# First supertile of a gated two-branch block: one batch for the mean squares, table work shared and re-placed, residual rows and input blocks in other idle buffers

## The diff under test

The first supertile:

- The eight blocks of squares are summed into one buffer by seven adds of VectorE, and TensorE reduces that one buffer (8 products of 128 by 128 with one column) where it reduced four. ScalarE no longer waits for TensorE between squares. The row of roots is spread over partitions in two halves.
- VectorE builds input tables 0 and 1 ahead of the normalized input, around the roots; tables 2 and 3 follow behind V blocks 1 and 2.
- GpSimd runs the first five doublings of `EC`, `ES` ahead of the roots, the sixth behind them, and the last one in six parts, five of them behind V blocks 0 to 4.
- TensorE's transposes of the input tables (`first_states`) and ScalarE's copies of them go from V to the first eight tiles of U; the eight `s5_in` steps follow at odd U tiles and at ZA tiles 0, 2, 4, 6.
- Output tables 2 and 3 go from VectorE to GpSimd; 0 and 1 are both built ahead of AD. The short kernels follow at AD tiles 0 to 2 (before 1, 3, 5, 7), and the four `s5_out` steps at tiles 7, 9, 11, 13 (before 12, 13, 14, 15).

Every supertile: residual rows 4 to 7 go into `gusz` (free once AD has read it) and no longer wait for the output of rows 0 to 3; blocks 4 to 6 of `xT` go into `hsh` and `s5`; only block 7 waits for a block to be read. Around the `ub` transfers, the ring loads are reordered.

```diff
+    xs_ = xq + [hsh[:, 8 * i:8 * i + 8, :, :].rearrange("p q r c -> p (q r c)").bitcast(F32) for i in range(2)] + [s5[:, 4:6, :].rearrange("p a b -> p (a b)")]
+    xs_ = xs_ + [xs_[0]]
+    rows = [xin[C][:] for C in range(4)] + [gusz[:, 2 * i:2 * i + 2, :].rearrange("p k t -> p (k t)").bitcast(F32) for i in range(4)]
...
             ub_write(st, 0)
-            next_w(0)
             ub_write(st, 1)
             ub_read(st, 0)
+            if st > 0:
+                next_p(34)
             ub_write(st, 2)
             ub_read(st, 1)
-            next_w(1)
+            if st > 0:
+                next_p(35)
             ub_write(st, 3)
             ub_read(st, 2)
+            next_w(0)
             ub_read(st, 3)
+            next_w(1)
             if nxt:
                 for C in range(4):
                     if st > 0:
-                        e.wait_ge(o_os, 8 * st - 3 + C)
+                        e.wait_ge(o_os, 8 * st - 7 + C)
...
+                for k in (4, 5):
+                    e.wait_ge(p_s5, 4 * st + 2 * k - 6)
+                    load_xT(st + 1, k)
+                e.wait_ge(o_cy, 8 * (st + 1))
+                load_xT(st + 1, 6)
...
-            for i in range(26, 32):
-                next_w(i)
-            for C in range(4):
-                if nxt:
-                    e.wait_ge(d_xn, 8 * (st + 1) + C + 1)
-                    load_xT(st + 1, 4 + C)
-                if C > 0:
-                    e.wait_ge(o_os, 8 * st + C)
-                    load_x(st, 3 + C, 0)
-            e.wait_ge(o_os, 8 * st + 4)
-            load_x(st, 7, 0)
-            for i in range(32, 36):
+            for C in range(4, 8):
+                if C == 4:
+                    e.wait_ge(p_ad, 16 * (st + 1))
+                load_row(st, C)
+                next_w(22 + C)
+            next_w(30)
+            next_w(31)
+            if nxt:
+                e.wait_ge(d_xn, 8 * (st + 1) + 1)
+                load_xT(st + 1, 7)
+            for i in range(32, 34 if nxt else 36):
                 next_w(i)
...
-        for j in range(4):
-            e.wait_ge(d_ad, j + 1)
-            for c in range(8):
-                i = e.matmul(bank(0)[:, c:c + 1], lhsT=SQ[:, (0, 2, 1, 3)[j], 128 * c:128 * c + 128], rhs=ONE[1][:, 0:1],
-                             start=(j == 0 and c == 0), stop=(j == 3), skip_group_check=True)
-            i.then_inc(p_sum, 1)
+        e.wait_ge(d_ad, 7)
+        for c in range(8):
+            i = e.matmul(bank(0)[:, c:c + 1], lhsT=SQ[:, 0, 128 * c:128 * c + 128], rhs=ONE[1][:, 0:1],
+                         start=(c == 0), stop=True, skip_group_check=True)
+        i.then_inc(p_sum, 1)
...
-                    elif C >= 4:
-                        first_states(2 * C - 8)
-                        first_states(2 * C - 7)
...
-                if i in (0, 3, 6, 9, 12, 15):
-                    s5_in(st, i // 3 if st == 0 else 2 + i // 3)
+                if st == 0 and i < 8:
+                    first_states(i)
+                elif st == 0 and i % 2 == 1:
+                    s5_in(st, (i - 9) // 2)
+                elif st > 0 and i in (0, 3, 6, 9, 12, 15):
+                    s5_in(st, 2 + i // 3)
...
-                if st == 0 and i in (1, 3, 5, 7):
-                    first_kernels(i // 2)
+                if st == 0 and i < 3:
+                    if i == 0:
+                        first_kernels(0)
+                    first_kernels(i + 1)
...
+        def add_squares(k):
+            e.wait_ge(a_s0, k + 1)
+            if k > 1:
+                e.wait_ge(d_ad, k - 1)
+            e.tensor_tensor(out=SQ[:, 0, :], in0=SQ[:, 0, :], in1=SQ[:, SQS[k], :], op=ALU.add).then_inc(d_ad, 1)
...
-        e.wait_ge(p_sum, 4)
+        input_table(0)
+        e.wait_ge(p_sum, 1)
         ts(ss8[:], bank(0)[:, 0:8], EPS, None, ALU.add, ALU.bypass)
         marks["ms"] = n_tab[0]
+        input_table(1)
         for k in range(8):
             xn(0, k)
-        input_table(0)
...
-                if st == 0 and i < 6:
-                    output_table(1 + i // 2, i % 2)
-                elif st == 0 and i == 7:
+                if st == 0 and i == 3:
                     kernel_rows()
...
+        for n in (1, 2, 4, 8, 16):
+            for part in range(6):
+                angle_step(n, part)
+        e.wait_ge(d_tab, marks["ms"])
+        e.tensor_tensor(out=rs8[:], in0=ss8[:], in1=mhalf[:].to_broadcast([128, 8]), op=ALU.pow).then_inc(o_r0, 1)
+        for gp in range(4, 8):
+            cast_w(gp)
+        for part in range(6):
+            angle_step(32, part)
+        angle_step(64, 0)
...
+                if st == 0 and C < 5:
+                    angle_step(64, C + 1)
...
+                if st == 0 and i < 12:
+                    output_table(2, i - 10)
+                elif st == 0:
+                    if i == 12 and nxt:
+                        e.wait_ge(a_sq, 8)
+                    output_table(3, i - 12)
...
-    LAG = (2, 4)
-    S5OUT = ((1, 4, 7, 10), (12, 13, 14, 15))
+    LAG = (2, 6)
+    S5OUT = ((1, 4, 7, 10), (7, 9, 11, 13))
```

More of the change, by code:

```diff
@@ L120, in build_program @@
     WM = s5[:, 0:2, :].rearrange("p a (h t) -> p (a h) t", t=128)
-    VF = [xin[T][:].rearrange("p (q r n c) -> p q r n c", q=4, r=2, n=8) for T in range(4)]
+    VF = [a.rearrange("p (q r n c) -> p q r n c", q=4, r=2, n=8) for a in (xin[0][:], xin[1][:], rs_bc[:], xin[3][:])]
     psA = es.enter_context(nc.psum_tensor("psA", [128, 8 * 512], F32))
@@ L128, in build_program @@
     q_xin = [sem("q_xin%d" % i) for i in range(4)]
-    q_xq = [sem("q_xq%d" % i) for i in range(4)]
+    q_xq = [sem("q_xq%d" % i) for i in range(7)]
+    q_row = [sem("q_row%d" % i) for i in range(4)]
     q_ubw = [sem("q_ubw%d" % i) for i in range(4)]
@@ L135, in build_program @@
     q_cast = [sem("q_cast%d" % i) for i in range(NR)]
-    q_wb = [sem("q_wb%d" % i) for i in range(NBLK)]
+    q_wb = [sem("q_wb%d" % i) for i in range(NR)]
     q_out = [sem("q_out%d" % i) for i in range(2)]
@@ L144, in build_program @@
         sem("d_" + n) for n in "tab ad xn bn mv rot gi scan za sp gu ya tq ty yb or".split()]
-    (o_tab, o_r0, o_ms, o_rs, o_mv, o_mvr, o_car, o_ua, o_hc, o_hs, o_cy, o_yb, o_os, o_or, o_st) = [
-        sem("o_" + n) for n in "tab r0 ms rs mv mvr car ua hc hs cy yb os or st".split()]
+    (o_tab, o_vt, o_r0, o_ms, o_rs, o_mv, o_mvr, o_car, o_ua, o_hc, o_hs, o_cy, o_yb, o_os, o_or, o_st) = [
+        sem("o_" + n) for n in "tab vt r0 ms rs mv mvr car ua hc hs cy yb os or st".split()]
     def blk_free(st, i):
@@ L161, in landed, with written @@
         return (q_cast if is_cast(gp) else q_ring)[gp % NR], 16 * n
+    def written(gp):
+        n = sum(g // NBLK == keep_until(g % NBLK) for g in range(gp % NR, gp + 1, NR))
+        return q_wb[gp % NR], 16 * n
     def wait_slot(e, gp):
@@ L168, in wait_slot, with load_x, load_row @@
             if (gp - NR) // NBLK == keep_until((gp - NR) % NBLK):
-                e.wait_ge(q_wb[(gp - NR) % NBLK], 16)
+                e.wait_ge(*written(gp - NR))
     marks = {}
     def sync(e):
-        def load_x(st, C, n):
+        def load_x(st, C):
             e.dma_start(out=xin[C % 4][:], in_=x_d[st * ST + 128 * C:st * ST + 128 * C + 128, :]).then_inc(q_xin[C % 4], 16)
+        def load_row(st, C):
+            e.dma_start(out=rows[C], in_=x_d[st * ST + 128 * C:st * ST + 128 * C + 128, :]).then_inc((q_xin + q_row)[C], 16)
         def load_xT(st, k):
-            e.dma_start(out=xq[k % 4], in_=xT_d[st, :, k, :]).then_inc(q_xq[k % 4], 16)
+            e.dma_start(out=xs_[k], in_=xT_d[st, :, k, :]).then_inc(q_xq[k % 7], 16)
         def load_w(gp):
@@ L356, in tensor @@
                          skip_group_check=True)
-        i.then_inc(p_sum, 1)
+            if c % 4 == 3:
+                i.then_inc(p_sum, 1)
         def first_spatial():
@@ L383, in first_kernels @@
                 e.wait_ge(a_zb, 8)
-            e.wait_ge(d_tab, marks["V", T])
+            if T < 2:
+                e.wait_ge(d_tab, marks["V", T])
+            else:
+                e.wait_ge(o_vt, 2 * (T - 1))
             for s in range(4):
@@ L437, in s5_out @@
                     e.wait_ge(a_vv, 8)
+                    e.wait_ge(o_vt, 4)
             else:
@@ L517, in tensor @@
                 tile(gp("ZA", ct // 2), 128 * (ct % 2), 256, 8, xh(h), (0, 1, 4, 5)[i % 4], p_za)
-                if st == 0 and i in (0, 2):
-                    s5_in(st, 6 + i // 2)
+                if st == 0 and i in (0, 2, 4, 6):
+                    s5_in(st, 4 + i // 2)
                 if i >= LAG[st == 0]:
@@ L616, in scalar @@
                 e.wait_ge(q_xin[k - 4], 16)
-                e.wait_ge(p_sum, 1 + (k - 4) // 2)
+                e.wait_ge(d_ad, k - 3)
             e.activation(out=SQ[:, SQS[k], :], in_=(xq[k] if k < 4 else xin[k - 4][:]), func=AF.Square).then_inc(a_s0, 1)
-        e.wait_ge(p_sum, 5)
-        e.activation(out=rs_bc[:], in_=pair(1), func=AF.Copy).then_inc(a_s0, 1)
+        for h in range(2):
```

(78 more changed lines are left out.)

55 lines of the change are left out of this document (29 added, 26 removed).

## The program it belongs to

```python
xn   = x * rsqrt(mean(x*x, -1) + EPS) * norm_gain
proj = xn @ w_in               # 1024 -> 7168: u_a, v_a, z_a (1024 each), x_b, z_b (512 each), g_a, g_b (1024 each)

# branch A: layernorm of gelu(v), mixed over positions in chunks of 128, per head of 8
v   = layernorm(gelu(v_a), a_ln_gain, a_ln_bias)
mix = einsum('hts,bcshd->bcthd', tril(a_spatial), v) + a_spatial_bias
y_a = (gelu(u_a) * mix * silu(z_a)) @ w_a_down

# branch B: 32 groups of 16 channels, 64 complex states each: h_t = Abar h_{t-1} + Bbar u_t
y_b = Re(C h) + d_skip * x_b                 # Abar, Bbar from lambda, log_dt, B
p, q = split(gelu(y_b) @ w_glu)
y_b = (p * sigmoid(q) * silu(z_b)) @ w_b_down

h   = x + (sigmoid(g_a) * y_a + sigmoid(g_b) * y_b) @ w_out
out = h * rsqrt(mean(h*h, -1) + EPS) * final_gain
```

## Baseline

| before | |
|---|---|
| three runs, us | 2321.98, 2554.49, 2606.12 (median 2554.49) |
| profiled execution, us | 2347.11 |
| its span on the slowest core, us | 2345.6 (cores 2280.3 to 2345.6) |
| TensorE busy (matmuls) | 2170.2 us, 93% of the span |
| VectorE, ScalarE, GpSimd busy | 1155.9, 823.4, 813.0 us |
| DMA | 343.11 MB, mean 146 GB/s |

### Its profile

The page is one execution under the profiler, slowest core; times in us unless marked ns, Lnnn a source line. Parts: engine busy times, 40 slices in busy tenths (PEclk is TensorE's granted clock), DMA queues, the critical chain, the costliest instruction groups (busy, mean ns, idle before and its releaser), DMA issues.

```text
span 2345.6 us, 36801 instructions; the slowest of 8 cores (2280.3 to 2345.6 us)
## 1 busy us (share of the span) xinstructions
PE 2170.2 (93%) x11200; PEld 1006.6 (43%) x11200; DVE 1155.9 (49%) x1854; ACT 823.4 (35%) x1250; POOL 813.0 (35%) x1097
## 2 busy tenths in 40 slices
PE   4689949799798999999999999999999999999995
PEld 3334424344343444444444444434444444444442
DVE  5638404385143842558134842559134852559132
ACT  2333212353124532254224532254224532253223
POOL 2734001572015701265015701265015711165015
PEclk9868879899899999999999999999999999999998
DMA  6735556774868548473437425373537426362413
GB/s 146 144 70 110 78 118 151 225 197 105 153 148 256 165 88 211 140 236 109 135 118 253 151 77 180 123 241 100 144 117 239 157 67 195 115 215 67 144 55 108
DMA packets 172236, 343.11 MB, mean 146 GB/s; under 512 B 89104, under 2 KB 89104, under 8 KB 172048
## 3 DMA queue, kind: packets, MB, share of 16 engines
q1 hardware_dynamic: 152464, 269.45, 38.2%
q0 software_dynamic: 19584, 71.31, 14.1%
HBM read 308.98 MB, written 69.48 MB: 161 GB/s over the span
## 4 chain that ended last, share of the span: by engine, by line
PE 68%; DMA 10%; POOL 7%; DVE 7%; issue 5%; ACT 2%; SPq 1%; DVEq 0%; POOLq 0%; ACTq 0%
PE psA L397 58%; PE psA L408 6%; DMA y<-s 5%; POOL s L1116 4%; DMA gyd<-ub 2%; PE psA L507 1%; DMA U<-ubd 1%; POOL s L1163 1%; DVE bn L985 1%; ACT vn L660 1%; DMA U<-gyd 1%; DVE xin L1075 1%; PE psA L426 1%; DVE s L957 1%; PE psA L448 1%
## 5 line engine op out<-in xcount | busy, mean ns | idle before, releaser
L397 PE MATMUL psA<-xnT,ring 128*128 128x512 bf16 x5056 | 1188.3, 385 | 7.4 <-DVE xnT L924 4.8
L397 PEld LDWEIGHTS psA<-xnT,ring 128*128 128x128 bf16 x5056 | 487.1, 99 | 581.9 <-issue 70.4
L1042 DVE SCALAR_TENSOR_TENSOR vn<-th,psA 128x512 bf16<-128x512 bf16 x128 | 88.1, 688 | 425.2 <-PE psA L397 425.2
L408 PE MATMUL psA<-ring,xnT 128*128 128x512 bf16 x1024 | 244.8, 400 | 29.6 <-ACT vn L660 18.0
L397 PE MATMUL psA<-gusz,ring 128*128 128x512 bf16 x1024 | 243.4, 382 | 0.0
L1233 POOL TENSOR_TENSOR szb<-tq,szb 128x512 bf16<-128x512 bf16 x64 | 73.7, 1152 | 470.7 <-DVE tq L1055 470.7
L408 PE MATMUL psA<-ring,vn 128*128 128x512 bf16 x1024 | 222.3, 379 | 0.0
L985 DVE BATCH_NORM_STATS2 bn<-psA 128x6 f32<-128x512 f32 x128 | 82.6, 687 | 186.2 <-ACT psA L665 185.4
L1065 DVE SCALAR_TENSOR_TENSOR tq<-th,psA 128x512 bf16<-128x512 bf16 x128 | 88.0, 687 | 174.3 <-PE psA L397 168.1
L408 PEld LDWEIGHTS psA<-ring,xnT 128*128 128x128 bf16 x1024 | 102.4, 102 | 163.4 <-issue 60.7
L707 ACT ACTIVATE th<-psA 128x512 bf16<-128x512 f32 x128 | 76.5, 598 | 273.0 <-PE psA L397 273.0
(11 more groups left out here) (131 smaller groups left out, 2280.5 us busy)
## 6 DMA issues: line engine op xcount, KB each, us to landing
ring<-wsc SPq DMA_DIRECT2D x216, 512.0 KB, 4.7
xin<-x SPq DMA_DIRECT2D x120, 512.0 KB, 5.4
ring<-wf POOLq DMA_DIRECT2D x72, 512.0 KB, 8.1
y<-s POOLq DMA_DIRECT2D x64, 512.0 KB, 6.8
wsc<-ring SPq DMA_DIRECT2D x36, 512.0 KB, 6.7
ub<-xT SPq DMA_DIRECT2D x30, 512.0 KB, 7.8
U<-xT SPq DMA_DIRECT2D x30, 512.0 KB, 6.2
ubd<-ub SPq DMA_DIRECT2D x32, 256.0 KB, 5.7
```

The lines of the kernel that those rows point to most:

```text
L397: i = e.matmul(bank(bk), lhsT=ring[slot][:, step * k + o:step * k + o + 128], rhs=rhs(k), start=(k == 0), stop=(k == nk - 1))
L408: i = e.matmul(bank(2 * pr + hf), lhsT=src[:, k, 128 * C:128 * C + 128], rhs=ring[slot][:, o:o + 512], start=(k == 0), stop=(k == 7))
L1042: e.scalar_tensor_tensor(out=yag[:, ct, 512 * h:512 * h + 512], in0=th[:, i % 4, :], scalar=1.0, in1=bank((6, 7, 2, 3)[i % 4]), op0=ALU.ad ...
```

## Forecast, written ahead of the run

The prediction took TensorE, busy for 93% of the span, to bound the kernel. It summed 17 (V) + 19 (GLU's wait) + 8 (second supertile and boundary) - 4 (start) = 40 us, from 2322 to 2282 us, range 2248 to 2320 us.

## Measured

Faster: a run takes 1.3% less time than it did.

The kernel after takes 2297.05 us (median of four runs, 2292.16 to 2297.45). Its ratio to the kernel before is 0.9868, 95% interval 0.9852 to 0.9884: 1.3% faster, some 30 us. Runs of before above 2330 us were disturbed and are left out of this comparison; the profiled execution of before was a milder case, in which cores 2 and 3 had about 120 us at 0.81 of full clock in the first supertile, so the rows of core 3 ahead of the prediction show that stage longer than most cores had it.

The account below looks back on a forecast made before the run.

Parts of the forecast that it names:

- Behind 917 us there is little to win: Later supertiles: TensorE's listed waits are only some 17 us in more than 1,400, so earlier rows and blocks gain little.
- 8 us for the second supertile and the boundary: Second supertile: its 14.5 us wait for GLU's input shrinks as fewer row loads collide; 8 us gained with the boundary.
- The first supertile decides: First supertile: most of the gain arises here, with 17 us in V, 19 us at GLU and 4 us lost at the start.
- The start: Start of the first supertile: three more adds and input table 0 delay it, fewer reductions give back 3 us; 4 us lost.
- V was to give 17 us net: V, first supertile: waits for the normalized block, state copies and cast weights shrink; 17 of 24 us remain after losses elsewhere.
- The 6.1 us for the short kernel stay: First supertile: TensorE's 6.1 us wait for the short kernel is unchanged, as it and its reader both move by five pairs.
- GLU's wait was to give 19 of 26.7 us: End of the first supertile: branch B's last step and its transfers come earlier, cutting TensorE's 26.7 us wait by 19 us.
- The way to the other side: First supertile: VectorE's and GpSimd's tables hold up AD, V's savings return in U, start 8 us later; about 2330 us.

## Looking back

### Why the prediction was wrong in its reasons

The prediction said 2282 us from 2322 us, a gain of 1.7%, with 2248 to 2320 us as range. Measured were 2297.05 us and 1.3%, inside the range. But the sum was made of the wrong parts: it counted 32 us for the first supertile, which lost some 8 us, and nothing for supertiles 3 to 8, which gave 24 us. That the two errors offset each other far enough to end inside the range was luck.

**The main cause.** The gain comes from the end of each later supertile. With only the rows, the input blocks and the ring loads changed the kernel took 2283.1 us, ratio 0.9833; with only the first supertile reworked it took 2326.7 us, ratio 1.0023. Supertiles 3 to 8 together went from 1590.0 to 1565.6 us. The mechanism: row loads waited for output rows, block loads for VectorE's reads, and both stood in one queue, so VectorE's last residual add started 7.5 us behind the end of WO, the closing product (0.2 us after). ScalarE's copies of `ub` therefore came 11.0 us behind WO and not 7.7, and TensorE then waited in V, the second projection, for the `ub` transfers and the normalization: 14.6 us behind 917 us in the median core, 1.9 us after. Putting either the rows or the blocks back alone left supertiles 3 to 8 at 1567.0 and 1565.8 us, so one side is enough when the ring loads are in their new order; the new order alone gave 5.9 us.

**"Behind 917 us there is little to win"** failed. The number was right, 17 us of listed waits, but it was set aside because it is small against 1,400 us, when the forecast gain was only 40 us. Those waits went almost wholly (1.6 us left), about 15 us, from supertiles 4 to 8. The third gave 9 us more: on core 4 it had one wait of 6.5 us for the `ub` transfers, and TensorE's granted clock was 0.85 and 0.90 of full in the two stretches of 14 us from 682 us on, against 1.00 after.

**8 us for the second supertile and the boundary** were right in size: the second supertile gave 5 us in the median core and 9 us on the four slower cores, which set the time. The wait for GLU's input that the term was read from hardly moved on the slowest core (14.5 us before, 14.3 us after); the wait for cast weights fell there from 4.5 to 1.9 us and on core 4 from 9.5 to 0.4 us.

**"The first supertile decides"**, with 32 us net, failed: the rework costs 9 us there (GB, the last projection, starts at 327.9 us with the loads changed alone, at 336.9 us with both). Term by term, medians of the eight cores, these two kernels compared:

- The start was to lose 4 us. TensorE's first projection starts at 63.7 us and not 52.2, so 11.5 us were lost. On core 4 it is 10.9 us, which split so: the adds of squares take 4.1 us more (9.0 for 4.9 us), VectorE's 28 other `TENSOR_TENSOR` operations among them 4.1 us more, and the reading of the sums stands 2.3 us longer behind input table 0. The three added adds were counted; that the work among them gets slower was not. It gets slower beside GpSimd's doublings, which now run there: the 20 operations that start before these end, at 40.1 us, take 7.9 us for 3.8 us, the 8 behind them 3.0 us in both kernels. With both input tables moved behind the normalized input, the first projection started 2.4 us earlier.
- V was to give 17 us net. V itself fell from 65.7 to 41.9 us, and the stretch from its end to AD, the down projection of branch A, grew from 88.8 to 98.4 us, which leaves 14 us. This part was nearly right: moving the first state transposes behind V moved the first rotation to U's tenth tile, VectorE stood 18 us for it, and then its chain of rotations made TensorE wait.
- "The 6.1 us for the short kernel stay" failed, and cost most. The prediction had maker and reader move up together. But the output tables made TensorE wait 8.9 us at the first tiles of AD, so the kernel rows went out at 251.2 us for 255.6, only 4 us earlier, while their reader had moved up five pairs of tiles. TensorE stood 10.8 us on core 4 where it had stood 3.1 us before the change. From AD to the start of GLU it took 83.7 us and not 67.0, and 22.2 us of that stood at 1.2 GHz where it had been 6.8.
- GLU's wait was to give 19 of 26.7 us. It fell on both kinds of cores, from 25.3 to 27.2 us to 18.2 to 22.2 on four and from 16.8 to 18.0 us to 10.3 to 13.6 on four, so by some 6 us; the stretch from GLU to GB fell from 36.3 to 32.6 us. With the outputs of branch B put back late, GB started at 327.9 us: the earlier outputs cost 14 us between AD and GLU and gave 4 us between GLU and GB.

**The way to the other side** was named rightly (a late start and tables that hold up AD), and it did come for the first supertile; the gain elsewhere hid it. What stays open: what the start costs if the doublings are moved away again, which no run tried, what parts the cores into two kinds, and whether the kernel with the outputs moved late is faster as a whole, as its interval spans 0.975 to 0.999.

### What to carry to other kernels

A wait that recurs in every stage is to be multiplied before it is called small: some 3 us in each of five supertiles and 9 us in a sixth made 24 of the some 30 us here, while the stage with the long waits lost time. When a consumer moves up, look at what makes its input: if the maker's end hardly moves, the wait grows by the rest, and with it the time at 1.2 GHz (here 22.2 us for 6.8 us from AD to GLU). A term of the sum is read from several cores, since one core's wait of 26.7 us was 16.8 us on another. Loads that wait for different engines are best kept from standing in turn in one queue; here freeing one side was enough, once the ring loads stood behind the urgent transfers.

### What the runs showed of the hardware

VectorE's scaled product of two tiles on 128x1024 took 1.27 us alone and 3.27 us when GpSimd's product of two tiles had started just ahead of it. VectorE, then GpSimd, kernel after, core 4:

```profile
917.55 1.27 DVE L961 SCALAR_TENSOR_TENSOR xnT<-hsh,par_s,rs_bc 128x1024 bf16<-128x1024 f32 x1
...
920.41 3.27 DVE L961 SCALAR_TENSOR_TENSOR xnT<-hsh,par_s,rs_bc 128x1024 bf16<-128x1024 f32 x1
```

```profile
920.24 2.36 POOL L1156 TENSOR_TENSOR s<-xin,fg_bc 128x1024 f32<-128x1024 f32 x1 [0.20 <-ACT xin L666]
```

GpSimd ends at 922.60 us and VectorE 1.08 us later, about the length of its own work. The Trainium skill says in "SBUF — State Buffer", section "SBUF: two separate sides", that a VectorE operation with two SBUF inputs and a GpSimd operation that reads SBUF share a port pair as a lock held for the whole instruction, so that the later one blocks. The trace agrees in this pair, 2.00 us longer beside one of 2.36 us. So work moved to GpSimd beside such operations is not free for VectorE. At the start of the kernel (core 4) the same 20 `TENSOR_TENSOR` operations of VectorE took 3.8 us before, with GpSimd idle, and 7.9 us after, with its doublings beside them; the 8 next ones, behind the doublings, took 3.0 us in both.
